# A decoder step with product-key experts: the second token group's routing split by blocks and spread over the last stage

## The diff under test

Stage 8 is now for the first group alone; the second group's queries and scores open stage 9. There TensorE scores three blocks a head. VectorE routes block 2 at once from PSUM, and after each head it uses up to five table-V rows of block 0. ScalarE copies the scores of block 3 and of the samples to SBUF (the samples of four heads share one tile, 32 partitions each). Block 3 is routed head by head between the batches of block 2, the samples in two passes between table-U rows beside the first half's products. SEGS takes the 128 table-V columns of block 0 in one piece ahead of block 2's table-U columns; a fetch waits for the routing of its 16 columns. The gates' exponentials and sums are taken once a block instead of once a head. The later 64 batches use a row in four batches of five instead of in each. The final gain is loaded four chunks before the products end.

```diff
-SEGS = ((0, 0, 0, 128), (0, 1, 0, 128), (1, 0, 0, 96), (0, 2, 0, 128), (1, 0, 96, 32), (0, 3, 0, 128),
-        (0, 4, 0, 32), (1, 4, 0, 32), (1, 3, 0, 128))
+SEGS = ((0, 0, 0, 128), (0, 1, 0, 128), (1, 0, 0, 128), (0, 2, 0, 128), (0, 3, 0, 128), (0, 4, 0, 32),
+        (1, 4, 0, 32), (1, 3, 0, 128))
...
-RING_END = 352
+RING_END = 384
...
+                if tb >= 2 and table == 0 and j % 16 == 0:
+
+                    g_.wait_ge(s_route, (0, PH, 2 * PH)[tb - 2] + j // 16 + 1)
...
+                    sp_.wait_ge(s_route, 2 * PH)
+                    sp_.dma_start(Xn[1], io["norm2_g"][0].partition_broadcast(P)).then_inc(s_g2b, 16)
                     for n in range(3, NK):
                         sp_.wait_ge(s_chunk, n - 2)
                         chunk(n)
-                    sp_.wait_ge(s_chunk, NK)
-                    sp_.dma_start(fgb, io["final_g"].partition_broadcast(P)).then_inc(s_gf, 16)
+                        if n == NK - 4:
+                            sp_.wait_ge(s_used, end_of(0, 4))
+                            sp_.dma_start(fgb, io["final_g"].partition_broadcast(P)).then_inc(s_gf, 16)
...
+                    def keep_scores(c):
+                        act.wait_ge(s_ks, 8 + c + 1)
+                        q = slice(NS * (c % 4), NS * (c % 4 + 1))
+                        act.activation(score3[:, c], scores_at(c, 1), ACT.Copy)
+                        act.activation(scoreS[c // 4][q], scores_at(c, 2)[q], ACT.Copy).then_inc(s_score3, 1)
...
+                    def top_keys(sc, from_psum):
+
+                        for u in range(2):
+                            did(v.max(vals1[:, u, 0:8], sc[:, u]))
+                        settle()
+                        for u in range(2):
+                            did(v.max_index(idx1[:, u, 0:8], vals1[:, u, 0:8], sc[:, u]))
+                        for u in range(2):
+                            ins = did(v.match_replace(left[:, u], vals1[:, u, 0:8], sc[:, u], -3e38))
+                        settle()
+                        for u in range(2):
+                            did(v.max(vals1[:, u, 8:16], left[:, u]))
+                        settle()
+                        for u in range(2):
+                            ins = v.max_index(idx1[:, u, 8:16], vals1[:, u, 8:16], left[:, u])
...
+                    def best_pairs(logits):
...
+                    def experts(dst):
...
+                        v.scalar_tensor_tensor(dst, pick1[:, 0, :], float(NK), pick1[:, 1, :], ALU.mult, ALU.add).then_inc(s_route, 1)
...
-                    for b in range(2):
-                        ins = v.scalar_tensor_tensor(Xn[b], h1[:, b, :], rstd[:, 2 + b:3 + b], gfb, ALU.mult, ALU.mult)
-                    ins.then_inc(s_xn, 1)
+                    v.scalar_tensor_tensor(Xn[0], h1[:, 0, :], rstd[:, 2:3], gfb, ALU.mult, ALU.mult).then_inc(s_xn, 1)
+                    v.wait_ge(s_xn, 1)
+
+                    for head in range(PH):
+                        v.wait_ge(s_ks, 8 + head + 1)
+                        top_keys(scores_at(head, 0), True)
+                        v.wait_ge(s_l1, 8 + head + 1)
+                        logits_done(best_pairs(gate1[:, 16 * head:16 * head + 16]), head == PH - 1)
+                        experts(eid1[:, 16 * head:16 * head + 16])
+                        use_rows(v, min(used[0] + 5, end_of(1, 0)))
                     cut_list(0)
-                    v.wait_ge(s_xn, 1)
-                    use_rows(v, RING_END)
+                    use_rows(v, end_of(1, 0))
                     v.wait_ge(s_lists, 1)
                     for k, t in batches(0, [0]):
                         coefficients(0, k, t)
                         use_some(v, 4)
+                    gates_of(2)
                     coefs(v, 2)
                     v.wait_ge(s_spread, 32)
+                    v.wait_ge(s_route, PH)
                     cut_list(1)
-                    use_some(v, 2)
-                    v.wait_ge(s_lists, 2)
-                    for k, t in batches(0, [1]):
-                        coefficients(0, k, t)
-                        if k % 2:
-                            use_some(v, 1)
-                    use_rows(v, end_of(1, 0))
...
+                    todo = batches(0, [1])
+                    for head in range(PH):
+                        v.wait_ge(s_score3, PH)
+                        top_keys(score3[:, head], False)
+                        settle()
+                        if head == 0:
+                            v.wait_ge(s_lists, 2)
+                        coefficients(0, *todo[4 * head])
+                        logits_done(best_pairs(gate1[:, P + 16 * head:P + 16 * head + 16]), head == PH - 1)
+                        coefficients(0, *todo[4 * head + 1])
+                        coefficients(0, *todo[4 * head + 2])
+                        experts(eid1[:, P + 16 * head:P + 16 * head + 16])
+                        coefficients(0, *todo[4 * head + 3])
...
-                    use_some(v, 96)
+
+                    for r in range(2):
+                        use_some(v, 40)
+                        top_keys(scoreS[r], False)
+                        settle()
+                        logits_done(best_pairs(gate1[:, 256 + 16 * r:256 + 16 * r + 16]), r == 1)
+                        experts(eid1[:, 256 + 16 * r:256 + 16 * r + 16])
+                    use_some(v, 28)
                     for k, t in batches(1, [0, 1]):
                         coefficients(1, k, t)
-                        use_some(v, 1)
+                        if k % 5 < 4:
+                            use_some(v, 1)
...
-            stage8(g)
+            if g == 0:
+                stage8()
```

More of the change, by code:

```diff
@@ L1291, in build_trunk, with stage8 @@
         SUMS = 8 * 16 + 8
[L1293 to L1296, removed]
+        def stage8():
+            tbs, nb, n_ = TBS[0], NBG[0], GN[0]
+            at_ = [0]
             def room(words, spec=None, **dims):
@@ L1334, in _ @@
                     for c in range(2, PH):
-                        sp_.wait_ge(s_qp, 16 * g + 2 * (c - 1))
+                        sp_.wait_ge(s_qp, 2 * (c - 1))
                         load_w(sp_, c % 2, w_q[:, :, HC * c:HC * (c + 1)])
[L1337 to L1340, removed]
+                    for a in range(2):
+                        sp_.wait_ge(s_qp, 2 * (PH - 1 + a))
+                        load_w(sp_, a, w_in[:, :, COL_L + HC * a:COL_L + HC * (a + 1)])
                 @block.tensor
@@ L1386, in _ @@
                     tiles = [(i, u) for i in range(nb) for u in range(2)]
[L1387 to L1390, removed]
                     for head in range(PH):
                         ks = [key_scores(head, i) for i in range(nb)]
-                        v.wait_ge(s_ks, 8 * g + head + 1)
+                        v.wait_ge(s_ks, head + 1)
                         for i, u in tiles:
@@ L1401, in _ @@
                         ins.then_inc(s_l1, 1)
-                        v.wait_ge(s_l1, 8 * g + head + 1)
+                        v.wait_ge(s_l1, head + 1)
                         for i, u in tiles:
@@ L1453, in _ @@
                         cols = slice(16 * head, 16 * head + 16)
-                        did(v.scalar_tensor_tensor(eidT.rearrange("p (b m) -> p b m", b=2)[:, :, cols],
+                        did(v.scalar_tensor_tensor(eid0.rearrange("p (b m) -> p b m", b=2)[:, :, cols],
                                                    pk[:, 0, 0:2], float(NK), pk[:, 1, 0:2], ALU.mult, ALU.add))
[L1456 to L1459, removed]
+                        v.wait_ge(s_gexp, head + 1)
                         did(v.tensor_reduce(gsum, gexp, AX.X, ALU.add))
@@ L1496, in build_trunk @@
         iota = const[:, C_IOTA:C_IOTA + NK]
-        fgb = at(43072, D)
+        fgb = Xn[0]
         junk2 = at(W_AT, D)
+        score3 = at(XN_AT + D, PH * 2 * NK, "p (c u n) -> p c u n", c=PH, u=2)
+        scoreS = [at(o, 2 * NK, "p (u n) -> p u n", u=2) for o in (K_AT + C_CAUSAL, 51104)]
+        prm_at = K_AT + C_END
+        left = at(E0_AT + 256, 2 * NK, "p (u n) -> p u n", u=2)
+        same = at(E0_AT + 256, 256, "p (m i) -> p m i", i=16)
+        picked1 = at(prm_at, 256, "p (m i) -> p m i", i=16)
+        best1 = at(prm_at + 256, 16)
+        sel1 = at(prm_at + 272, 16).bitcast(U32)
+        pick1 = at(prm_at + 288, 32, "p (a m) -> p a m", a=2)
+        cand1 = at(51360, SUMS)
+        vals1 = at(51360 + SUMS, 32, "p (u k) -> p u k", u=2)
+        idx1 = at(51392 + SUMS, 32, "p (u k) -> p u k", u=2).bitcast(U32)
+        idxf1 = at(51424 + SUMS, 32, "p (u k) -> p u k", u=2)
+        cand1b = at(K_AT + C_COMB, SUMS)
+        selp1 = stats[:, 0:32].rearrange("p (a m) -> p a m", a=2).bitcast(U32)
+        selpf1 = stats[:, 32:64].rearrange("p (a m) -> p a m", a=2)
+        gsum1 = carry.rearrange("p n c -> p (n c)")[:, 0:8]
+        qc1 = at(43072, 2 * 2 * GN[1], "p (a u t) -> p a u t", a=2, u=2)
         s_cut, s_cutT, s_lists = sem("list_parts"), sem("list_parts_T"), sem("lists_by_slot")
```

(130 more changed lines are left out.)

71 lines of the change are left out of this document (30 added, 41 removed).

## What the kernel has to compute

```python
def _peer(xt, p):                       # xt: tokens x 2048, normed
    q = (xt @ p['peer_wq']).reshape(t, 8, 2, 128)              # 8 heads, two half queries
    s1 = einsum('thd,nd->thn', q[:, :, 0], p['peer_k1'])       # 128 keys each
    s2 = einsum('thd,nd->thn', q[:, :, 1], p['peer_k2'])
    v1, i1 = top_k(s1, 16);  v2, i2 = top_k(s2, 16)
    cand = v1[..., :, None] + v2[..., None, :]                 # 16 x 16 pairs
    best, sel = top_k(cand, 16)
    eid  = (i1 * 128 + i2)[sel]                                # 128 experts a token of 16384
    gate = softmax(best)
    act  = gelu(einsum('tkd,td->tk', p['peer_u'][eid], xt))    # rows of table U
    return einsum('tk,tkd->td', gate * act, p['peer_v'][eid])  # rows of table V
```

## Where the time went without the edit

| stretch of the profiled execution, us | what runs | us | TensorE busy | VectorE busy | GpSimd busy | granted clock | DMA share |
|---|---|---|---|---|---|---|---|
| 2560 to 2726 | second group's routing | 166 | 106.28 | 159.83 | 0.00 | 0.83 | 0.20 |
| 2746 to 3079 | batches of block 1 | 333 | 62.08 | 313.51 | 286.71 | 0.50 | 1.00 |
| 3079 to 3184 | batches of block 2 | 105 | 63.95 | 71.06 | 22.00 | 0.50 | 0.58 |
| 3184 to 3633 | products, first half | 449 | 448.37 | 262.62 | 123.82 | 1.00 | 0.99 |
| 3633 to 3840 | 64 batches | 207 | 129.03 | 194.08 | 61.05 | 0.51 | 0.92 |
| 3840 to 4281 | products, second half | 441 | 441.00 | 275.44 | 123.78 | 1.00 | 1.00 |
| 4281 to 4407 | last rows, final norm | 126 | 14.60 | 110.73 | 82.14 | 0.56 | 0.92 |

### Its profile

One profiled execution on the slowest core, in us unless ns is written; L12 is line 12 of the kernel. 1 busy time (PEld: TensorE's weight loads), 2 busy tenths in 40 slices (PEclk: granted clock), 3 DMA queues, 4 the chain that ended last, 5 costly groups with the idle time before them and its releaser, 6 DMA issues. The chain is left out here.

```text
span 4406.9 us, 33325 instructions
## 1 busy us (share of the span) xinstructions
PE 3401.8 (77%) x12703; PEld 2285.6 (52%) x12703; DVE 2648.8 (60%) x3886; ACT 673.2 (15%) x1696; POOL 1446.1 (33%) x868
## 2 busy tenths in 40 slices
PE   7979998969668888878887692111699996699990
PEld 6868887856543333566665471111544445544440
DVE  2350001848974444655657579999665549966668
ACT  2420000002222221000000100222600007500010
POOL 0000000025514444444546401888232212322236
PEclk9989999989888888989998896555599995599995
DMA  5334444459958777899989831999599998999999
GB/s 165 122 105 153 153 153 131 148 194 386 356 191 335 328 321 321 320 355 361 360 312 392 322 119 69 393 409 411 215 421 424 423 378 311 327 423 423 423 423 372
DMA packets 367761, 1316.36 MB, mean 299 GB/s; under 512 B 19525, under 2 KB 237286, under 8 KB 238578
## 3 DMA queue, kind: packets, MB, share of 16 engines
q0 software_dynamic: 124416, 939.58, 52.9%
q1 hardware_dynamic: 242398, 374.30, 24.0%
q10 hardware_dynamic: 788, 0.36, 0.0%
HBM read 1307.33 MB, written 6.83 MB: 298 GB/s over the span
## 5 line engine op out<-in xcount | busy, mean ns | idle before, releaser
L227 POOL DMA_INDIRECT area<-in_peer_u_dram,area x544 | 936.2, 1721 | 2220.1 <-DVE area L238 981.1
L238 DVE CUSTOM_DVE_ANT_0 area<-area 128x2048 f32<-128x2048 f32 x544 | 1231.0, 2287 | 252.4 <-DMA area<-in_peer_u_dram,area 250.6
L1651 PE MATMUL PS<-area 128*128 128x512 f32 x2048 | 879.3, 592 | 0.0
L244 DVE SCALAR_TENSOR_TENSOR area<-area 128x2048 f32<-128x2048 f32 x288 | 676.8, 2350 | 203.3 <-DMA area<-in_peer_v_dram,area 179.6
L227 POOL DMA_INDIRECT area<-in_peer_v_dram,area x288 | 462.5, 1606 | 649.4 <-DVE area L244 548.0
L1651 PEld LDWEIGHTS PS<-area 128*128 128x128 f32 x2048 | 389.1, 190 | 489.8 <-issue 489.8
L1637 PE MATMUL PS<-area 128*128 128x64 f32 x1024 | 251.2, 427 | 394.3 <-issue 245.6
L1129 PE MATMUL PS<-area 128*128 128x256 f32 (+1 forms) x2048 | 485.5, 400 | 37.0 <-DMA area<-in_w_in_dram 32.0
L1129 PEld LDWEIGHTS PS<-area 128*128 128x128 f32 x2048 | 396.9, 194 | 123.9 <-DMA area<-in_w_in_dram 33.8
L1637 PEld LDWEIGHTS PS<-area 128*128 128x128 f32 x1024 | 228.2, 328 | 418.5 <-issue 293.4
L1214 PE MATMUL PS<-area 128*128 128x256 f32 (+1 forms) x1280 | 283.5, 384 | 31.4 <-DMA area<-in_w_out_dram 28.0
(11 more groups left out here) (249 smaller groups left out, 2515.3 us busy)
## 6 DMA issues: line engine op xcount, KB each, us to landing
area<-in_peer_v_dram SPq DMA_DIRECT2D x128, 1024.0 KB, 9.0
area<-in_w_in_dram SPq DMA_DIRECT2D x56, 2048.0 KB, 8.2
area<-in_w_out_dram SPq DMA_DIRECT2D x16, 2048.0 KB, 8.6
area<-in_peer_wq_dram SPq DMA_DIRECT2D x16, 2048.0 KB, 8.7
area<-in_w_att_up_dram SPq DMA_DIRECT2D x16, 1024.0 KB, 5.7
area<-in_w_lru_up_dram SPq DMA_DIRECT2D x16, 1024.0 KB, 8.7
area<-in_peer_u_dram,area POOLq DMA_INDIRECT x544, 10.1
area<-in_x_prompt_dram SPq DMA_DIRECT2D x8, 1024.0 KB, 7.2
```

What stands on the lines that cost most here:

```text
L227: g_.indirect_dma_start(ring[SLOT[c]], None, io[("peer_u", "peer_v")[table]][0], bass.IndirectOffsetOnAxis(ap=slot_col(eid0, eid1, tb, j), ...
L238: v.tensor_tensor_reduce(row, row, Xn[(0, 1, 0, 1, 0)[tb]], 1.0, 0.0, ALU.mult, ALU.add, act).then_inc(s_used, 1)
L244: v.scalar_tensor_tensor(dst, row, act, dst, ALU.mult, ALU.add).then_inc(s_used, 1)
L1651: ins = pe.matmul(PS[:, 4 * b + q, :], spread[i // 32][:, i % 32, P * b:P * (b + 1)], vrows[n % 3][:, 512 * q:512 * (q + 1)], start=False, ...
```

## Timing with the edit

New time over old: 0.9949, so faster.

The changed kernel takes 4380.42 us, median of 7 runs (4375.6 to 4390.68), against 4402.15 us (4397.48 to 4409.27, 7 runs) for the kernel before. The ratio is 0.9949, with a 95% interval of 0.9938 to 0.9961: 22 us less, between 17 and 27 us. The profiled execution of the kernel before, 4408.91 us, lies at the upper end of its runs; that of the changed kernel, 4380.42 us, is at its median. The two traces therefore differ by more than the medians: the spans are 4406.9 and 4378.6 us, 28.3 us apart.

The account below looks back on a forecast made before the run. VectorE was taken to set the pace where the change acts; -20 us at the first spreading batch and +3 us of stalls gave about -17 us, to 4385 us, range 4369 to 4402.

Parts of the forecast that it names:

- 20 us gained up to the first batch of block 1: Ahead of the first spreading batch: six rows (15 us), one row scaling, copies and a block boundary (some 6 us) go.
- 3 us given back to stalls: Block 2's 32 batches: VectorE's 12.2 us of routing and coefficients just fits 12.5 us; 3 us allowed for stalls.
- The size of a one-block head: VectorE's routing of only the third block: searches shrink to a third, small operations hardly; 9 us a head, 73 for eight.
- The head loop stays as long, and six rows behind it go: VectorE's head loop: 73 us routing plus 93 us rows is about the former 164 us; six rows behind it (15 us) go.
- one of two row scalings: Path to the first spreading batch: one scaling leaves, with copies and a block boundary together some 6 us.
- The samples' routing: Its 18 us on VectorE fall into the dense products, where VectorE had stood idle 38.48 us before the next batch.
- Fewer rows in the late batches: Later batches drop from 64 rows to 52, but the same loop holds them at 3.12 us, so no gain.
- The way to slower: Fetched rows fight query weights for DMA, single-block routing takes 12 us a head: 24 us more in each of two stretches, near 4430.

## Review

### Why the prediction was right in its sum and partly wrong in its reasons

The prediction was 4385 us, 17 us less, from 20 us gained up to the first batch of block 1 and 3 us given back to stalls. Measured were 22 us (17 to 27).

- **Main cause, shown.** From the first head of the second group's routing to the first batch of block 1, VectorE's sum of work sets the time. A head over three blocks took 20.49 us, over one block 9.08 us: 8 x (20.49 - 9.08) = 91 us left (some 6 us of it the sums of the gates, now taken once a block). 32 rows of block 0 entered, 77 us at 2.42 us each. Two row scalings, the copies and a block boundary, 6.7 us, left too, and a wait of 1.7 us for ScalarE's list came in. That makes 19 us, and the trace shows 185.8 us becoming 166.8 us. With block 3's routing put back into this stretch, and its waits adjusted, the first batch came 72 us later and the kernel took 4448.39 us, slower than before.
- **The size of a one-block head was right.** The estimate of 9 us stands against 9.08 us measured; a third of the 20.49 us for three blocks would have been 6.8 us. The traces show why: three times the elements cost 958 instead of 425 ns, so about 158 ns of each such operation does not shrink with its size. The Trainium skill has such a fixed cost in "VectorE: DVE Perf Modes", section "The TRN2 errata — SBUF-src ops pay a fixed extra latency per instruction": for a float32 add of two tensors with N elements a partition it gives (N + 151) / 0.96 ns, checked there at 512 and 2048. Applied as an estimate to the comparison of two tensors here, 256 and 768 elements would take 424 and 957 ns; this trace agrees with 425 and 958 ns.
- **"The head loop stays as long, and six rows behind it go" was right as a sum, but names no cause.** With four rows a head instead of five, the six rows stood ahead of the first batch again (14.63 us), and it still came 164.8 us after the first head, against 166.8 us. What counts is not the place of the rows but 91 us of routing against 77 us of rows. One term was misread: the prediction let one of two row scalings leave the path, and both left it.
- **Rows between heads are worth 48 us because TensorE is slower than one block's routing.** With all rows behind the heads, VectorE waited 8.3 us ahead of each head from the second to the seventh, since scores come every 17.5 us and a head takes 9.08 us; the kernel took 4427.41 us. The prediction counted the rows as work to be done and named neither TensorE's pace nor these waits.
- **The 3 us of stalls beside block 2's batches did not come.** Nine us of routing and four coefficient pairs had 12.5 us there; the batches turned at 3.11 us with the routing and without it, and the stretch became 1.9 us shorter, as the row uses ahead of its first batch had gone. The samples' routing cost nothing beside the products: VectorE was still idle 37.5 us ahead of the late batches. Fewer rows in the late batches (51 of 64 by the diff, not 52) gave nothing, as forecast: 198.6 us in both.
- **A term that the prediction lacked.** In the traces the batches of block 1 take 325.1 us instead of 333.4 (334.1 in a second trace of the kernel before), since VectorE waits 9.4 us for rows instead of 17. An earlier fetch of these rows is not the cause: with it held back, to 8.7 us ahead of the first batch against 7.0 us in the kernel before, the stretch took 323.7 us. Nor are the loads of the first two table-V chunks: in the kernel before they are done before the first of these rows is fetched. With the two loads moved onto the first of these rows the stretch took 328.7 us, so they cost about 4 us (one execution) where they meet, which they do in neither kernel. The rows came in more slowly in the kernel before, at 392 and 386 GB/s in its two traces against 409 GB/s, with a DMA share of 1.00 in all three; why is open. It is also open how much of the 8 us is there without the profiler: the timed difference is 22 us (17 to 27), and the other stretches add up to 19 us (21 us gained, 2 us lost from the products on).
- **The way to slower did not happen.** Query weights and fetched rows shared the DMA in the head loop, where it moved 302 GB/s; from the first head on TensorE waited 1.1 us in all for weights, and a head took 9.08 us, not 12.

### What to carry to other kernels

In a stretch that one engine bounds, count that engine's whole work there, both what leaves and what enters, and don't put a gain down to the last item in the queue: moving that item changes nothing while the engine has no wait. Work that is moved out is free where another loop sets the pace, as long as it fits into that loop's period; here 9 us of routing and four coefficient pairs fitted 12.5 us with nothing lost. When an operation is split into smaller ones, price the pieces by a row of the smaller shape, and fill the waits that a now quicker engine has for its producer.

### What the runs showed of the hardware that was not expected

Where two 1 MB chunk loads met the first rows of a stretch that lives on gathered rows, the rows came later: VectorE waited 12.7 instead of 9.4 us for them in all over the next 325 us, and the stretch was 3.6 us longer (one execution of each). A full DMA share is no fixed rate: in the 100 us that begin 20 us behind the first batch, gathered rows moved at 392 and 386 GB/s in the two traces of the kernel before, at 409 GB/s in the changed kernel and at 419 GB/s with the fetch of block 2's rows held back, with a share of 1.00 or 1.01 in all four.
